# Value groups of the paged cache moved from behind the last four input-product tiles into the attention steps

**Trace summary.** How to read it: one execution, slowest core, us unless ns; L and a number is a source line. 1 busy time by engine, 2 the same in 40 slices (tenths; PEclk the granted TensorE clock), 3 DMA queues, 4 the chain that set the end, 5 groups by cost and what they waited for, 6 DMA issues and landing times.

```text
span 1324.4 us, 28416 instructions
## 1 busy us (share of the span) xinstructions
PE 1306.4 (99%) x11612; PEld 1242.3 (94%) x11612; DVE 786.1 (59%) x1044; ACT 454.4 (34%) x602; POOL 544.2 (41%) x245
## 2 busy tenths in 40 slices
PE   9999999999999999999999999999999999999997
PEld 8999999999999999999989974499999999999996
DVE  2465767797655453232887898767887555440045
ACT  3421244443323322221533326653533322321123
POOL 3434333365556564443200002023466555563353
PEclk9999999999999999999999999999999999999999
DMA  7222232233333333222799989952332332332211
GB/s 263 94 66 79 72 90 82 71 98 98 86 93 97 95 103 110 87 81 64 247 335 378 400 293 350 330 176 80 96 86 88 95 89 86 101 110 89 90 41 65
DMA packets 84577, 180.56 MB, mean 136 GB/s; under 512 B 25994, under 2 KB 26123, under 8 KB 83987
## 3 DMA queue, kind: packets, MB, share of 16 engines
q1 hardware_dynamic: 83810, 175.57, 40.2%
q0 software_dynamic: 688, 3.92, 1.0%
HBM read 173.40 MB, written 6.05 MB: 135 GB/s over the span
## 4 chain that ended last, share of the span: by engine, by line
PE 95%; DVE 3%; DMA 1%; ACT 1%; issue 0%; SPq 0%; ACTq 0%; DVEq 0%
PE ps L1133 84%; PE ps L1593 2%; PE ps L1666 1%; PE ps L1291 1%; PE ps L1527 1%; DVE pj L2428 1%; PE ps L1642 1%; PE ps L1653 1%; DMA pages<-in_cache_v 0%; DMA x<-in_xt 0%; PE ps L1257 0%; PE ps L1434 0%; PE ps L1695 0%; PE ps L1347 0%; DVE x L1949 0%
## 5 line engine op out<-in xcount | busy, mean ns | idle before, releaser
L948 POOL TENSOR_TENSOR wl<-raw,wh 128x1024 fp32r<-128x1024 f32 (+1 forms) x163 | 451.7, 2771 | 496.8 <-ACT wh L461 491.4
L1133 PE MATMUL ps<-xh,wh 128*128 128x260 f32 x2112 | 433.8, 287 | 1.2 <-DVE xl L1954 0.6
L1133 PE MATMUL ps<-xl,wh 128*128 128x260 f32 x2112 | 428.1, 284 | 0.0
L1133 PE MATMUL ps<-xh,wl 128*128 128x260 f32 x2112 | 426.6, 284 | 0.0
L461 ACT ACTIVATE wh<-raw 128x1024 fp32r<-128x1024 f32 (+1 forms) x178 | 199.0, 1118 | 528.6 <-PE ps L1133 528.6
L1133 PEld LDWEIGHTS ps<-xh,wh 128*128 128x128 f32 x2112 | 329.4, 189 | 8.7 <-issue 5.3
L1133 PEld LDWEIGHTS ps<-xl,wh 128*128 128x128 f32 x2112 | 328.9, 189 | 0.0
L1133 PEld LDWEIGHTS ps<-xh,wl 128*128 128x128 f32 x2112 | 327.5, 189 | 0.0
L1133 PE MATMUL ps<-hh,wh 128*128 128x260 f32 x704 | 142.1, 283 | 0.0
L1133 PE MATMUL ps<-hh,wl 128*128 128x260 f32 x704 | 141.5, 282 | 0.0
L1133 PE MATMUL ps<-hl,wh 128*128 128x260 f32 x704 | 141.3, 282 | 0.0
(11 more groups left out here) (365 smaller groups left out, 1453.1 us busy)
## 6 DMA issues: line engine op xcount, KB each, us to landing
raw<-in_w_f_in SPq DMA_DIRECT2D x88, 512.0 KB, 3.6
pages<-in_cache_kt SPq DMA_DIRECT2D x128, 256.0 KB, 4.7
pages<-in_cache_v SPq DMA_DIRECT2D x128, 256.0 KB, 4.7
raw<-in_w_f_out SPq DMA_DIRECT2D x32, 704.0 KB, 4.1
raw<-in_w_ab_in SPq DMA_DIRECT2D x23, 512.0 KB, 3.6
raw<-in_w_cd_in SPq DMA_DIRECT2D x20, 512.0 KB, 5.8
raw<-in_w_ab_out SPq DMA_DIRECT2D x8, 512.0 KB, 3.6
raw<-in_w_cd_out SPq DMA_DIRECT2D x8, 512.0 KB, 6.5
```

What stands on the lines that cost most here:

```text
L948: nc.gpsimd.tensor_tensor(wl[:, j % SPLIT, 0:b * P], raw[:, j, 0:b * P], wh[:, j % SPLIT, 0:b * P].bitcast(F32), ALU.subtract).then_inc(w_ ...
L1133: mm = nc.tensor.matmul(out[h], w[:, slot, block_at * P:block_at * P + P], rows[k][:, HT * h:end if h else HT], start=start and a, stop=st ...
```

**Old kernel.**

- median of 3 runs: 1327.53 us (1325.54 to 1328.11)
- the profiled execution's own time: 1326.27 us
- its span: 1324.4 us
- TensorE busy: 1306.4 us, 99% of the span
- VectorE busy: 786.1 us, 59%
- loads of cached value pages: 128, of 256.0 KB each

**Reference program.**

```python
def _mixer_cd(x, past, conv_prev, p):
    w_in, b_f, conv_w, conv_b, ln_g, ln_b, w_out = p
    b_, l_, _ = x.shape
    q, k, v, f, a, gate = _split(x @ w_in, CD_SPLITS)
    hs = lambda t: t.reshape(b_, l_, FOX_HEADS, FOX_HD)
    q, k, v = hs(q), hs(k), hs(v)
    logf = jax.nn.log_sigmoid((f + b_f).astype(F32))
    if past is None:
        o_c = _fox_prompt(q, k, v, logf)
    else:
        o_c = _fox_sample(q, k, v, logf, *past)      # k_past, v_past: pages gathered by page_table
    u = a * jax.nn.sigmoid(gate)
    y_d, conv_state = _causal_dwconv(u, conv_prev, conv_w)
    y_d = jax.nn.silu(_layernorm(y_d + conv_b, ln_g, ln_b))
    out = jnp.concatenate([o_c.reshape(b_, l_, -1), y_d], axis=-1) @ w_out
    return out, k, v, logf.astype(x.dtype), conv_state
```

**Change tried.** No value group is done behind tiles 16 to 19 any more. The eight that stood there are done in the steps 0 to 12, which now hold two or three each; step 13 holds one instead of two. `stage_p(2)` and `stage_p(3)` move from VectorE's work beside tiles 18 and 19 into steps 1 and 3, and samples 4 and 5 are staged in steps 5 and 7 instead of 2 and 4. As the sum of `VALUES_BEHIND` is now zero, SyncE asks for the first 36 groups before its wait for the last product tile, where it asked for 44, and for the other 28 behind it.

```diff
-VALUES_BEHIND = {16: 2, 17: 2, 18: 2, 19: 2}
-STEP_VALUES = (2, 2, 1, 2, 1, 1, 1, 2, 2, 2, 1, 2, 2, 2, 0, 0)
+VALUES_BEHIND = {}
+STEP_VALUES = (3, 2, 2, 3, 2, 2, 2, 3, 2, 2, 2, 3, 2, 1, 0, 0)
...
-STAGED_IN = {2: 4, 4: 5, 8: 6, 10: 7}
+STAGED_IN = {1: 2, 3: 3, 5: 4, 7: 5, 8: 6, 10: 7}
...
                     if (i, j) == (4, 2):
-                        stage_p(2)
                         unit_max(0)
                         add_decay(1)
                         maxima(1)
                     elif (i, j) == (4, 3):
                         maxima_diagonal(1, 6)
-                        stage_p(3)
```

**Predicted.** It took VectorE to bound the last tiles and value pages, nearly as much as TensorE, the steps. 18 us, plus 1 or 2 for the stream's imperfect start, less 1 for the earlier start, gave 1346 us, range 1338 to 1356.

**Outcome.** Change in run time: +2.0%.

The changed kernel takes 1354.45 us (median of 4 runs, 1353.77 to 1355.04) against 1327.12 us before: 27.3 us more, a ratio of 1.0205 with a 95% interval of 1.0193 to 1.0217. In the profiled executions the span grew from 1324.4 to 1351.9 us. TensorE's busy time rose only from 1306.4 to 1312.0 us, and its share fell from 99% to 97%: it waits more.

A forecast was written before the change was run, and what follows sets the result against it.

The forecast's parts named there:

- some 19: Whole kernel: 18 us for the later last value group, plus 1 or 2 for the stream's start, less 1 for earlier steps.
- VectorE binds the last tiles: Last tiles: the chain runs through VectorE's evacuations and taps; from 794 to 800 us VectorE busy 5.51 of 6, TensorE 3.08.
- The strongest rival named: Last tiles: TensorE binds, steps begin 8 us earlier, pages beat 405 GB/s; about 1324 us; no own chance, faster 0.02, same 0.03.
- pages come at 405 GB/s at best: Steps: a DMA share of 1.06 at 405 GB/s is as fast as value pages come, 2.6 us per 1 MB group.
- the stream of some 27 groups takes 70 us and 3 more: Steps: late groups need 70 us plus some 3 for the last landing; last value group at about 877 us, not 859.
- The slow case: Steps: pages at 315 GB/s, as when slots came free late, put the last value group nearer 890 us; no chance given.
- the steps would begin up to a microsecond sooner: Start of the steps: taking eight value groups from the tiles gains at most about a microsecond, through two stagings leaving VectorE.
- the late groups be asked for from 803 us: Step 0: five slots allow four groups ahead; the next loads come when its value groups start, at about 803 us.
- 1 or 2 us: Start of the late page stream in the steps: 1 or 2 us added to the time for its imperfect start.
- TensorE's eight added microseconds would fit into the waits: Steps: the eight moved value groups, some 1.04 us of TensorE each, fit into the waits.
- the steps of the kernel before were bound nearly as much by the pages as by TensorE: Steps before the change: DMA share 1.06 at 405 GB/s, last value group awaited for 6.37 us, until about 859 us.
- The microsecond expected of the two stagings: Last tiles: two stagings leaving VectorE's work there bring the steps forward by at most about a microsecond.

**Why the prediction was right, and where it was off.**

The main cause is the late page stream. The eight value groups behind the last tiles were what freed page slots there. Without them no page was asked for from 763 to 800 us (the DMA moved 0 GB/s from 776 to 788 us, where it had moved 153 and 327), and 27 groups of 1 MB were still to be asked for at 810.9 us, when the first group of step 0 had been used. From about 818 us on the DMA ran full at about 405 GB/s, and TensorE waited 12.6 us for pages instead of 0.2. The steps took 90.95 us instead of 68.91. With the pages asked for and freed as before, and eight groups computed twice so that the steps held as much of TensorE's work as in the changed kernel, the kernel was 10.1 us over the one before instead of 27.3; in the changed kernel with half of the late pages left out, 12.9 us. The direction was forecast and is clear of noise; the size, 27.3 us against some 19, lies near the upper end of the range.

Right: that VectorE binds the last tiles. With the value groups gone, TensorE waited 6.8 us for VectorE to evacuate tile 18 instead of 0.9, and VectorE took the same path and began that evacuation within half a microsecond of before (783.35 against 782.91 us). The strongest rival named, that TensorE binds there and the steps come 8 us earlier, thereby fell.

Right in size: that pages come at 405 GB/s at best and that the stream of some 27 groups takes 70 us and 3 more. It took 75.7 us, from 810.9 to the last value group at 886.6. (The slow case beside it was added up wrong: 27 groups at 315 GB/s take 90 us, so the last would start at about 896 us, not nearer 890.)

Wrong: that the steps would begin up to a microsecond sooner and the late groups be asked for from 803 us. The steps began 5.4 us later, the requests at 810.9 us. That is the largest part of what was missed: 1346 us was forecast, 1354.45 measured. Of the 7.9 us that the requests came late, 5.7 are the later start of the first group of step 0 (808.8 instead of 803.1 us), and 2.1 its own work: its slot came free only when the group was done, not when it started, for which the forecast had 1 or 2 us. Two new losses lie in the late start. TensorE, left without work, fell to the lower of its two clock levels, 1.2 instead of 2.4 GHz: the granted clock was 0.54 of the full one from 782 to 788 us, after a stretch in which TensorE was busy 1.34 us of 6, and the scores done there took 2.08 us instead of 1.13. And the idle DMA brought the convolution state early, so that GpSimd's products on it, of 2.10 us the first, began at 796.6 us beside VectorE's last four taps, which took 5.42 us instead of 2.65. With dummy matmuls in the gap the steps began 1.4 us sooner, and with the state also asked for later, at 800.85 us, the start of before within 0.4 us; the kernel was then still 22.6 us over the one before, as the stream stayed as long.

The Trainium skill (SBUF — State Buffer, section "SBUF: two separate sides") says that a VectorE instruction with two SBUF inputs and a GpSimd instruction that reads SBUF hold a shared port pair one at a time, and that the other waits for the whole instruction. This trace agrees: the tap that began at 796.7 us, beside the GpSimd product of 796.6 to 798.7, ended at 799.3 and took 2.56 us where the median is 0.75.

Half right: that TensorE's eight added microseconds would fit into the waits. In the changed kernel they seem to, since the DMA is full from 818 to 884 us and TensorE still waits 12.6 us; no run took them out and left the pages late. But they are not free: with the pages on time the steps were bound by TensorE without a gap and took 75.85 us, 6.9 more than before. So in that run TensorE's side of the change alone cost 6.9 us in the steps, the granted clock of 0.59 at their start (806 to 812 us) included.

Misread: that the steps of the kernel before were bound nearly as much by the pages as by TensorE, as its last value group was awaited for 6.37 us. Those are the time of its load, from the request to the landing; TensorE did other work of the steps meanwhile and stood 0.2 us, and it was busy for 67.71 of the 68.91 us of the steps. This did not hurt the forecast, as the late stream took longer than TensorE.

The microsecond expected of the two stagings that left VectorE's tiles was 0.2 us: that is what the later of the two took in the chain before (0.14 and 0.08 us).

**What to carry to other kernels.**

Work that an engine does in another's shadow may be worth nothing by its own time and much by what it releases: before moving a consumer later, count the buffers it frees and the loads that wait for them, at the rate that the profile shows. How long an engine waited is read from its own idle time, not from the length of a load in the chain. A transfer engine's idle stretch can't be made up for later where it already runs full; work in a gap can also hold up a clock, and delay a load that would otherwise start another engine at a bad moment.

**What the runs showed of the hardware that was not expected.**

With only the first 64 of the 128 rows of each late page loaded, the kernel saved no time (1362.79 against 1354.45 us). Where such loads had queued up and the DMA was full, from 819.5 to 821.5 us, they moved 205 GB/s, where loads into all 128 partitions moved 405. The Trainium skill (SBUF — State Buffer, section "Door 1: The DMA port swizzle") says that the rate depends on how many of the 16 ports the partitions reach; by its table, partitions 0 to 63 reach eight of them. The half of the rate measured there agrees. It was not what set the pace afterwards: from 830 to 886 us the DMA was busy only 0.60 of the time and moved 179 GB/s. A request for such a load took SyncE longer, 0.47 us instead of 0.33, for half the data, and at one request each 0.65 us SyncE's requests alone held the loads to 202 GB/s; the runs do not show why the requests took longer.
